# The channel stage of a decoder block: halo columns inside each slot's up matmul, causal convolution read from PSUM

**Profiler page.** The page is one execution under the profiler, slowest core; times in us unless marked ns, Lnnn a source line. Parts: engine busy times, 40 slices in busy tenths (PEclk is TensorE's granted clock), DMA queues, the critical chain, the costliest instruction groups (busy, mean ns, idle before and its releaser), DMA issues.

```text
span 2374.8 us, 35408 instructions; the slowest of 8 cores (2359.7 to 2374.8 us)
## 1 busy us (share of the span) xinstructions
PE 1850.2 (78%) x12884; PEld 1098.5 (46%) x12884; DVE 996.5 (42%) x1143; ACT 1124.5 (47%) x1183; POOL 613.8 (26%) x555
## 2 busy tenths in 40 slices
PE   5577867777786688788888888788668888887799
PEld 2234534444453566666666666533323333333344
DVE  0233333333332535446354333166645555555222
ACT  1243433444342578677677787623235545544000
POOL 1456665666564200000000000045520000000000
PEclk8789988989997899999999999889878888888799
DMA  9823323323323313213211105134362222221533
GB/s 230 144 91 89 95 80 94 106 81 98 103 85 104 101 23 99 85 37 112 79 52 41 41 1 94 32 116 148 126 86 27 27 27 27 27 22 14 120 107 107
DMA packets 149747, 188.76 MB, mean 79 GB/s; under 512 B 57718, under 2 KB 119542, under 8 KB 146828
## 3 DMA queue, kind: packets, MB, share of 16 engines
q1 hardware_dynamic: 90412, 156.49, 22.0%
q0 software_dynamic: 59168, 30.02, 10.4%
HBM read 172.35 MB, written 44.12 MB: 91 GB/s over the span
## 4 chain that ended last, share of the span: by engine, by line
PE 42%; ACT 18%; issue 14%; DVE 10%; POOL 10%; DMA 4%; ACTq 0%; SPq 0%; DVEq 0%; POOLq 0%
ACT arena L987 11%; PE psum L1470 9%; PE psum L923 8%; PE psum L1483 6%; PE psum L899 6%; POOL arena L694 6%; PE psum L433 4%; POOL arena L701 3%; PE psum L1301 3%; DVE arena L1527 2%; DVE arena L1529 2%; PE psum L404 2%; ACT arena L1504 2%; DVE arena L624 2%; ACT arena L501 1%
## 5 line engine op out<-in xcount | busy, mean ns | idle before, releaser
L987 ACT ACTIVATE arena<-psum 128x1536 bf16<-128x1536 f32 x392 | 549.5, 1441 | 180.2 <-PE psum L899 125.2
L923 PE MATMUL psum<-arena 128*128 128x256 bf16 x2304 | 322.2, 277 | 113.9 <-ACT arena L987 113.6
L1470 PE MATMUL psum<-arena 128*128 128x512 bf16 x1408 | 369.3, 429 | 0.0
L433 PE MATMUL psum<-arena 128*128 128x512 bf16 x1312 | 336.2, 417 | 1.4 <-DVE arena L635 1.4
L899 PE MATMUL psum<-arena 96*128 96x256 bf16 x2304 | 324.3, 278 | 9.8 <-DVE arena L1035 6.9
L923 PEld LDWEIGHTS psum<-arena 128*128 128x128 bf16 x2304 | 205.9, 98 | 203.6 <-issue 168.1
L899 PEld LDWEIGHTS psum<-arena 96*128 96x128 bf16 x2304 | 226.4, 99 | 47.8 <-issue 15.8
L1470 PEld LDWEIGHTS psum<-arena 128*128 128x128 bf16 x1408 | 149.2, 108 | 199.4 <-issue 76.4
L433 PEld LDWEIGHTS psum<-arena 128*128 128x128 bf16 x1312 | 137.1, 107 | 172.5 <-issue 57.1
L624 DVE TENSOR_REDUCE arena<-arena 128x8 f32<-128x512 f32 x82 | 56.1, 684 | 309.5 <-ACT arena L521 309.4
L404 PE MATMUL psum<-arena 128*128 128x128 bf16 x528 | 48.8, 247 | 176.0 <-POOL arena L694 176.0
(11 more groups left out here) (145 smaller groups left out, 2190.3 us busy)
## 6 DMA issues: line engine op xcount, KB each, us to landing
arena<-xw SPq DMA_DIRECT2D x80, 512.0 KB, 4.3
arena<-ada_w SPq DMA_DIRECT2D x32, 512.0 KB, 3.7
arena<-wup POOLq DMA_DIRECT2D x44, 256.0 KB, 5.2
arena<-ada_w SPq DMA_DIRECT2D x8, 1024.0 KB, 16.0
arena<-w_in POOLq DMA_DIRECT2D x8, 1024.0 KB, 49.3
VS<-arena SPq DMA_DIRECT2D x16, 512.0 KB, 3.5
KS<-arena SPq DMA_DIRECT2D x16, 512.0 KB, 3.3
SGS<-arena SPq DMA_DIRECT2D x8, 1024.0 KB, 6.7
```

The costliest lines, as they stand in the source:

```text
L433: mm = e.matmul(bank(zb), lhsT=hv[:, k, :], rhs=W[:, k, col:col + 512], start=k == 0, stop=k == 7)
L923: mm = e.matmul(bank(out_bank(slot), 256), lhsT=Vaug[hb_][:, 2 * n + ktl, :], rhs=PT[n_e % 3][:, 2 * i + ktl, :], start=first and ktl == 0 ...
L987: e.activation(out=pf[:, 0:n], in_=psum[:, it["sp"] * 1536:it["sp"] * 1536 + n], func=AF.Exp).then_inc(ex_s, 1)
L1470: mm = e.matmul(bank(j % 6), lhsT=W[:, k, which * 128:(which + 1) * 128], rhs=h2T[:, k, c * 512:(c + 1) * 512], start=k == 0, stop=k == 7)
```

**Old kernel.**

- time, median of 3 runs: 2442.38 us (2374.66 to 2447.71)
- profiled execution: time 2376.31 us, span of the slowest core 2374.8 us, cores 2359.7 to 2374.8 us
- busy share of the span: PE 78%, ACT 47%, PE weight load 46%, DVE 42%, POOL 26%
- mean granted TensorE clock: 0.905
- chain that ended last: PE 42%, ACT 18%, issue 14%, DVE 10%, POOL 10%, DMA 4%
- of it, lines of the channel stage: L1470 9%, L1483 6%, L1527 2%, L1529 2%, L1504 2%

**Task.**

```python
# one decoder layer, D_MODEL=1024, D_FF=2816, BATCH=2, SEQ=8192; x fp32
h = rms_norm(x, norm1_g) * (1 + scale1) + shift1
q, k, v, p, g_attn, g_pool = split(h @ w_in)
attn = moba_attention(rms_norm(q), rms_norm(k), v, rel_bias)      # 3 selected blocks of 256 and the own one
pool = multiscale_pool(p) @ pool_w * pool_scale
merged = sigmoid(g_attn) * (attn @ w_branch_attn) + sigmoid(g_pool) * (pool @ w_branch_pool)
x = x + gate1 * (merged @ w_out)

h2 = rms_norm(x, norm2_g) * (1 + scale2) + shift2
u = causal_dwconv(h2 @ w_up, conv_w, conv_b)     # 3 taps: positions t-2, t-1, t, per channel; 5632 channels
u_g, u_v = split(u)
x = x + gate2 * ((silu(u_g) * u_v) @ w_down)
```

**Patch.**

`h2T` becomes eight slots of 258 columns, each with its two halo columns ahead of its 256 tokens; the halo is transposed and multiplied by the flag once, on VectorE, at the end of the merge. Each up matmul is one slot of 258 columns, two slots (two banks) to a step, in a ring of four such steps over all eight banks. `abuf`, the ScalarE copies, and the halo matmuls and multiplies of each unit are gone: ScalarE's tap 2 and VectorE's taps 1 and 0 read PSUM at column offsets 2, 1 and 0, in steps of 512 tokens. The product with the SiLU moves to GpSimd. Up weights have three buffers, and one row block of the down weights is loaded for each pair of units; the down projection waits for the product only from its 21st matmul on.

```diff
--- before.py
+++ after.py
@@ -192,7 +192,7 @@
         T3y = Alloc(184.5, 200.5)
         Wba = T3y([4, 1024], BF16)
         Wbp = T3y([4, 1024], BF16)
-        h2T = Alloc(145.5, 178.5)([8, QT], BF16)
+        h2T = Alloc(145.5, 177.75)([8, 8, 258], BF16)
         T3 = Alloc(60.5, 129)
         poolw = T3([4, 128], BF16)
         Am = T3([16, 128], BF16)
@@ -217,16 +217,18 @@
         h2b = [T3([1024], BF16) for _ in range(2)]
 
         mT = Alloc(6.5, 94.5)([22, 2048], BF16)
-        T4 = Alloc(94.5, 145.5)
-        abuf = [T4([8, 258], F32) for _ in range(2)]
-        ubuf = [T4([8, 256], F32) for _ in range(2)]
+        T4 = Alloc(94.5, 114.5)
+        ub = [T4([8, 256], F32) for _ in range(2)]
         sgu = T4([8, 256], BF16)
-        convw = T4([3, 44], F32)
-        convb = T4([44], F32)
-        Wup = [T4([8, 256], BF16) for _ in range(2)]
-
-        Wd = [Alloc(178.5, 206)([11, 1024], BF16), Alloc(145.5, 178.5)([11, 1024], BF16)]
-        T5 = Alloc(94.5, 145.5)
+        T4b = Alloc(129.25, 144.5)
+        Wup = [T4b([8, 256], BF16) for _ in range(3)]
+        convw = T4b([3, 44], F32)
+        convb = T4b([44], F32)
+        WdA = Alloc(177.75, 206)([14, 1024], BF16)
+        WdB = Alloc(114.5, 129)([7, 1024], BF16)
+        WdC = T4b([1024], BF16)
+        Wd_row = lambda i: WdA[:, i, :] if i < 14 else WdB[:, i - 14, :] if i < 21 else WdC
+        T5 = Alloc(94.5, 114.5)
         x1l = [T5([1024], F32) for _ in range(2)]
         ot = [T5([1024], F32) for _ in range(2)]
         tmp5 = T5([1024], F32)
@@ -1340,10 +1342,9 @@
                     if x >= 1:
                         e.wait_ge(sq3_s, x)
                     e.activation(out=junk3[0:n], in_=xo[x % 3][0:n], func=AF.Square, accum_out=sm[:, 0:1]).then_inc(sq3_s, 1)
-                elif kind == "tr":
-                    n = 16 if x == 16 else 128
+                elif kind == "tr" and x < 16:
                     e.wait_ge(tr3_s, x + 1)
-                    e.copy(h2T[:, :, x * 128:x * 128 + n], bank16(0).rearrange("p (k t) -> p k t", t=128)[:, :, 0:n]).then_inc(h2T_s, 1)
+                    e.copy(h2T[:, :, x // 2, 2 + x % 2 * 128:130 + x % 2 * 128], bank16(0).rearrange("p (k t) -> p k t", t=128)).then_inc(h2T_s, 1)
 
 
         def vector_merge(e):
@@ -1373,6 +1374,12 @@
                     sm = small3[0:n, (x % 4) * 4:(x % 4) * 4 + 4]
                     e.wait_ge(rs3_s, x + 1)
                     e.scalar_tensor_tensor(out=tmp3[x % 2][0:n], in0=xo[x % 3][0:n], scalar=sm[:, 2:3], in1=G2rep[0:n], op0=ALU.mult, op1=ALU.mult).then_inc(n3_s, 1)
+                elif kind == "tr" and x == 16:
+                    e.wait_ge(tr3_s, 17)
+                    e.wait_ge(hflag_in, 16)
+                    e.tensor_tensor(out=h2T[:, :, :, 0:2],
+                                    in0=bank16(0).rearrange("p (k t) -> p k t", t=128)[:, :, 0:16].rearrange("p k (s c) -> p k s c", c=2),
+                                    in1=hflag.rearrange("p (s c) -> p s c", c=2).unsqueeze(1).to_broadcast([128, 8, 8, 2]), op=ALU.mult).then_inc(h2T_s, 1)
 
 
         def gpsimd_merge(e):
@@ -1400,43 +1407,43 @@
                     e.tensor_tensor(out=h2b[x % 2][0:n], in0=tmp3[x % 2][0:n], in1=shift2rep[0:n], op=ALU.add).then_inc(h2b_s, 1)
 
 
-        Wup_in = [sem("Wup_in%d" % i) for i in range(2)]
+        Wup_in = [sem("Wup_in%d" % i) for i in range(3)]
         conv_in = sem("conv_in")
-        Wd_in = [sem("Wd_in%d" % i) for i in range(2)]
-        hmm_s, hd_s, umm_s, ac_s, c0_s, c1_s, c2_s, silu_s, mT_s = (
-            sem(n) for n in ("up_halo_mm", "up_halo", "up_mm", "up_copied", "conv0", "conv1", "conv2", "silu", "mT"))
+        Wd_in = sem("Wd_in")
+        umm_s, c0_s, c1_s, c2_s, silu_s, mT_s = (sem(n) for n in ("up_mm", "conv0", "conv1", "conv2", "silu", "mT"))
         x1l_in = [sem("x1l_in%d" % i) for i in range(2)]
         out_out = [sem("out_out%d" % i) for i in range(2)]
         dmm_s, dg_s, dx_s = (sem(n) for n in ("down_mm", "down_gated", "x2"))
 
 
         def gpsimd_wup(e, fp):
-            wi = fp % 2
-            if fp >= 2:
-                e.wait_ge(umm_s, 8 * (fp - 1))
+            wi = fp % 3
+            if fp >= 3:
+                e.wait_ge(umm_s, 8 * (fp - 2))
             e.dma_start(out=Wup[wi][:, :, 0:128], in_=wup_v[:, :, fp * 128:(fp + 1) * 128]).then_inc(Wup_in[wi], 16)
             e.dma_start(out=Wup[wi][:, :, 128:256], in_=wup_v[:, :, 2816 + fp * 128:2816 + (fp + 1) * 128]).then_inc(Wup_in[wi], 16)
 
         def gpsimd_channel(e):
             e.wait_ge(brmm_s, 40)
-            gpsimd_wup(e, 0)
-            gpsimd_wup(e, 1)
+            for fp in range(3):
+                gpsimd_wup(e, fp)
             e.wait_ge(n3_s, 17)
             e.wait_ge(omm_s, 34)
             e.wait_ge(sq3_s, 17)
+            e.wait_ge(h2T_s, 17)
             for i in range(3):
                 e.wait_ge(x1_out[i], 16 * (6, 5, 5)[i])
-            e.dma_start(out=Wd[0], in_=wd_v[:, 0:11, :]).then_inc(Wd_in[0], 16)
-            for fp in range(2, 22):
-                gpsimd_wup(e, fp)
-            e.wait_ge(umm_s, 176)
-            e.dma_start(out=Wd[1], in_=wd_v[:, 11:22, :]).then_inc(Wd_in[1], 16)
+            for fp in range(22):
+                if fp >= 1 and fp + 2 < 22:
+                    gpsimd_wup(e, fp + 2)
+                e.dma_start(out=Wd_row(fp), in_=wd_v[:, fp, :]).then_inc(Wd_in, 16)
+                e.wait_ge(silu_s, fp + 1)
+                e.wait_ge(c2_s, 8 * fp + 8)
+                e.tensor_tensor(out=mT[:, fp, :].rearrange("p (s t) -> p s t", t=256), in0=sgu, in1=ub[1], op=ALU.mult).then_inc(mT_s, 1)
 
         def sync_channel(e):
             e.wait_ge(brmm_s, 40)
-            e.wait_ge(h2b_s, 17)
             e.dma_start(out=convw, in_=convw_d).then_inc(conv_in, 16)
-            e.wait_ge(conv_in, 16)
             e.dma_start(out=convb, in_=convb_d).then_inc(conv_in, 16)
             e.wait_ge(mT_s, 22)
             for ti in range(2):
@@ -1450,37 +1457,37 @@
             e.wait_ge(out_out[1], 128)
 
 
+        def up_banks(j, lo):
+            return psum[:, (j % 4) * 1024:(j % 4) * 1024 + 1024].rearrange("p (s t) -> p s t", t=512)[:, :, lo:lo + 256]
+
+
         def tensor_channel(e):
             e.wait_ge(h2T_s, 17)
+            e.wait_ge(od_s, 34)
             for u in range(44):
                 fp, which = u // 2, u % 2
-                W = Wup[fp % 2]
-                e.wait_ge(Wup_in[fp % 2], 32 * (fp // 2 + 1))
-                if u >= 1:
-                    e.wait_ge(hd_s, u)
-                for k in range(8):
-                    mm = e.matmul(psum[:, 7 * 512 + which * 16:7 * 512 + which * 16 + 16], lhsT=W[:, k, which * 128:(which + 1) * 128], rhs=h2T[:, k, 2048:2064],
-                                  start=k == 0, stop=k == 7)
-                mm.then_inc(hmm_s, 1)
-                for c in range(4):
-                    j = 4 * u + c
-                    if j >= 6:
-                        e.wait_ge(ac_s, j - 5)
-                    for k in range(8):
-                        mm = e.matmul(bank(j % 6), lhsT=W[:, k, which * 128:(which + 1) * 128], rhs=h2T[:, k, c * 512:(c + 1) * 512], start=k == 0, stop=k == 7)
+                W = Wup[fp % 3]
+                if which == 0:
+                    e.wait_ge(Wup_in[fp % 3], 32 * (fp // 3 + 1))
+                for st_ in range(4):
+                    j = 4 * u + st_
+                    if j >= 4:
+                        e.wait_ge(c2_s, j - 3)
+                    for i in range(2):
+                        for k in range(8):
+                            mm = e.matmul(bank((j % 4) * 2 + i, 258), lhsT=W[:, k, which * 128:(which + 1) * 128], rhs=h2T[:, k, 2 * st_ + i, :], start=k == 0, stop=k == 7)
                     mm.then_inc(umm_s, 1)
-            e.wait_ge(ac_s, 176)
-            e.wait_ge(Wd_in[0], 16)
-            e.wait_ge(mT_s, 22)
+            e.wait_ge(c2_s, 176)
+            e.wait_ge(Wd_in, 352)
             for ti in range(NOWN):
                 for half in range(2):
                     yb = (ti % 2) * 2 + half
                     if ti >= 2:
                         e.wait_ge(dg_s, 2 * (ti - 2) + half + 1)
                     for i in range(22):
-                        if ti == 0 and half == 0 and i == 11:
-                            e.wait_ge(Wd_in[1], 16)
-                        mm = e.matmul(bank(yb), lhsT=mT[:, i, ti * 128:(ti + 1) * 128], rhs=Wd[i // 11][:, i % 11, half * 512:(half + 1) * 512],
+                        if ti == 0 and half == 0 and i >= 20:
+                            e.wait_ge(mT_s, i + 1)
+                        mm = e.matmul(bank(yb), lhsT=mT[:, i, ti * 128:(ti + 1) * 128], rhs=Wd_row(i)[:, half * 512:(half + 1) * 512],
                                       start=i == 0, stop=i == 21)
                     mm.then_inc(dmm_s, 1)
 
@@ -1489,53 +1496,40 @@
             e.wait_ge(h2b_s, 17)
             e.wait_ge(tr3_s, 17)
             e.wait_ge(conv_in, 32)
-            for u in range(44):
```

(62 more changed lines are left out.)

**After the run.** Run time went down by 6.0%.

| | before | after |
|---|---|---|
| time, median | 2409.74 us of 4 runs (2374.66 to 2447.71) | 2232.97 us of 4 runs (2231.41 to 2324.32) |
| profiled execution | 2376.31 us, span 2374.8 us | 2231.41 us, span 2229.9 us |
| chain that ended last | PE 42%, ACT 18%, issue 14%, DVE 10% | PE 50%, ACT 16%, issue 13%, DVE 6% |

The ratio after to before is 0.9396, 95% interval 0.9369 to 0.9424: the change makes the kernel 6.0% faster, some 145 us. (The highest times of either kernel are executions in which the cores of one die ran at a lower clock; the ratio leaves them out.)

What follows compares the result with a forecast made beforehand. Before, a loop between engines bounds the up projection; after, TensorE, VectorE close behind. Savings of 136 us there and 15 us behind it, less under 1 us, together 150, make 2376 into 2226, set at 2240 for spread, range 2200 to 2315.

Steps and rivals of the forecast that it cites:

- the loop over the halo multiply: Up projection: TensorE idle 70 us until the halo multiply, which waits for the convolution; removing it makes 451 us 315 us.
- the low clock: Up projection: granted clock 0.84 against 1.00 in the gapless down projection; full clock expected after the change.
- The sum for TensorE: Up projection, per pair: 128 matmuls of 258 columns at about 0.11 us, 14.1 us; stage 22 x 14.3 = 315 us.
- VectorE close behind: Up projection, per pair: 16 VectorE steps of 512 elements from PSUM, 12 to 13 us, just under TensorE's bound.
- The end of the stage: Down projection: loses most of 18.8 us of waits, less some 3 us, plus a few us at half clock: 15 us.
- the sum: Whole kernel: 136 us from up projection, 15 us from down projection, under 1 us halo cost; together 150 us, 2376 becomes 2226.
- the halo step: End of the merge, on VectorE: added cost under 1 us.
- The 14 us on top: Whole kernel: forecast set at 2240 instead of 2226, as earlier timed runs lie up to 72 us above their lowest.
- The way to the other side: Up projection: VectorE steps 1.2 us instead of 0.8, 19 to 20 us a pair, time near 2360; within 2% 0.05.

**Why the prediction was right.**

The forecast was 2240 us in a range of 2200 to 2315; measured are 2232.97 us and a ratio of 0.9396 (0.9369 to 0.9424). The main cause of the gain: in the kernel before, each unit of the up projection started only when VectorE had multiplied the halo columns of the unit before. Once a pair VectorE came to this multiply only behind a chain through all three engines: last chunk copied, three taps, product. That made 20.5 us a pair with 3.3 us of idle time for TensorE, and the gaps brought its granted clock down to 0.84. With only that wait loosened, by means of a second halo bank, and everything else as before, the kernel took 2254.66 us (ratio 0.9481, 0.9453 to 0.9508), some 123 of the 145 us; the up projection fell from 445 to 317 us.

- What bounds the stage. The prediction named the loop over the halo multiply and the low clock as its companion. Right. The waits for the halo multiply made 70.2 us before and 0.4 us with the second bank. The same 1408 matmuls of 512 columns took 369.3 us busy at a clock of 0.84 and 312.6 us at 1.00. So the up projection's 133 us are 70 us of idle time, some 57 us of clock and a few us of halo matmuls. The Trainium skill, TensorE: Matmul & The Clock Gate, section HAM oscillation, describes a kernel in which TensorE waits for a DMA in every tile and starts every tile at the lower clock. The trace agrees for the start behind a gap, here one that VectorE makes: 32 matmuls took 9.80 us behind a gap of 3.35 us and 7.07 us otherwise.
- That the low clock came from the gaps, and not from the load. Shown: one wait of 3.3 us a pair added to the changed kernel took some 120 us (2354.03 us, clock 0.88), on the slowest core 70 us idle and 46 us in slower matmuls, with no work added.
- The sum for TensorE, 128 matmuls at 0.11 us and 14.3 us a pair with margin, 315 us for the stage: measured 14.2 and 312.1 us. The spacing of 256-column matmuls elsewhere in the same trace (0.11 us) carried over to 258 columns as it stood.
- VectorE close behind. Forecast 12 to 13 us a pair; its steps took 0.75 us, 16 of them 12.0 us busy. With the product put back on it, VectorE became the bound at 14.50 us a pair and the kernel took 2244.72 us: the move to GpSimd is worth some 12 us, no more. GpSimd's product took 4.10 us, forecast 4.7.
- The end of the stage, forecast 15 us less: measured 17.9. The waits ahead of and inside the down projection fell from 18.8 to 3.3 us, 15.5 us, as forecast. The other 2.4 us are its 704 matmuls, 153.5 us busy instead of 155.9: the prediction named a few us at the lower clock, but its 15 us leave hardly room for them.
- What the late load of the down weights costs by itself was no term of the sum. With the changed kernel loading half of them late again it took 2253 us, 20 us more, where 10 to 14 us had been expected from the 8.5 us of waiting in the kernel before. Those were the rest of a 23 us load behind another wait of 10.4 us. A last releaser's row shows what is left of a wait, not what it costs once the ones in front of it go.
- The sum was 150 us, measured 144.9, and some of that is luck. The 451 us of the up projection were the width of the stretch that was read; from its first to its last matmul it took 445.1 us, and 5.3 us of the stretch lay behind the last matmul, in the wait for the product that the 18.8 us count again. Put right, the terms are 130 + 15 - 1 = 144 us. Measured are 133.0 us and 17.9 us, each 3 us more, and against them a start of the up projection 6.0 us later on the slowest core, for which the sum had 1 us, the halo step (its VectorE instruction took 0.29 us). The 14 us on top, which made 2240 of 2226, came from the spread of the timed runs and from nothing in the kernel.
- The way to the other side, steps of 1.2 us on VectorE because the banks and the memory are shared, did not come: the steps took 0.75 us, beside GpSimd's product as without it.

What of the gain is the convolution straight from PSUM? With the down weights late the changed kernel takes 2253 us, and the kernel before with one more halo bank, which loads them late too, takes 2255 us. Between these two stand the copies, the halo matmuls, the whole-buffer passes, the third buffer of up weights and the place of the product: together 2 us. The parts are not additive (the shorter end only pays once the weights are there), so the 20 us of the weights seem to need the short chain from PSUM as well: with the second halo bank the down projection still waited 14.7 us for the product. The second halo bank with early weights was not tried, so how the last 22 us divide between weights and chain stays open.

**What to carry to other kernels.**

When two or three engines each wait in turn, follow the chain of waits around one period and look for the small instruction that closes the loop; here a multiply of 0.17 us in VectorE's order held TensorE for 3.3 us a pair, and letting TensorE run one unit ahead of it, with one more bank for its input, was worth 123 of the 145 us of the whole rewrite. A gap in TensorE's stream can cost more than its idle time: here gaps of some 3.3 us once a pair cost 0.4 to 0.8 of their idle time again in slower matmuls (core by core 27 to 48 us for 70 us with the added wait, 43 to 57 us for 70 us in the kernel before), and gaps of 0.26 us left the clock at 1.00. Before removing a wait, look at what else is still in flight behind it: a transfer whose wait looks short can be the next to end last.

**What the runs showed of the hardware.**

- VectorE steps with one input in PSUM and one in SBUF did not suffer from GpSimd: 0.75 us with and without GpSimd's product beside them. The changed kernel's timeline, first the product and a step beside it, then a step without it:

```profile
1901.87 4.10 POOL L1442 TENSOR_TENSOR arena<-arena 128x2048 bf16<-128x2048 bf16 x1 [7.64 <-DVE arena L1525]
...
1903.17 0.75 DVE L1523 SCALAR_TENSOR_TENSOR arena<-psum,arena 128x512 f32<-128x512 f32 x1
...
1908.79 0.75 DVE L1523 SCALAR_TENSOR_TENSOR arena<-psum,arena 128x512 f32<-128x512 f32 x1 [0.49 <-ACT arena L1508]
```

- An add with both inputs in SBUF did suffer: 2.07 us for 1024 elements when it started 0.99 us before the end of a GpSimd instruction, 1.23 us for the same add without one. In the timeline of the kernel before:

```profile
1714.85 2.35 POOL L1400 TENSOR_TENSOR arena<-arena 128x1024 bf16<-128x1024 f32 x1
...
1716.21 2.07 DVE L1370 TENSOR_TENSOR arena<-arena 128x1024 f32<-128x1024 f32 x1 [0.17 <-DVE arena L1366]
...
1725.69 1.23 DVE L1370 TENSOR_TENSOR arena<-arena 128x1024 f32<-128x1024 f32 x1 [0.17 <-DVE arena L1366]
```

  The Trainium skill, SBUF — State Buffer, section SBUF: two separate sides, says that of VectorE's instructions without a two-port mode only those with two SBUF inputs are held up by a GpSimd instruction that reads SBUF. The rows agree. So the convolution read from PSUM and the product on GpSimd go together well; how the old steps, with both inputs in SBUF, would have fared beside the product was not tried.
- A VectorE instruction that waits for nothing started before the one ahead of it had ended: 0.66 us behind the start of an instruction of 0.75 us, and one that waited for its result 0.85 us behind. The Trainium skill, VectorE: DVE Perf Modes, section The DRAIN you can't avoid, says that the next instruction starts when the pipeline is empty, and earlier when it is not held; the trace agrees.
- ScalarE's activation with a scale and a bias for each partition took 0.776 us for 512 elements from PSUM (changed kernel), its plain copy 0.585 us (kernel before).
